# Meta tokens' values as fp32 matmuls in column strips, and gathered rows turned by halves

## The chip, the cores and the metric

The kernel runs on one core of a Trainium2 chip. The metric is the device time of one execution in microseconds, as the median of several runs. Five engines work side by side, each through its own queue in order: TensorE (PE; its weight loads are listed as PEld), VectorE (DVE), ScalarE (ACT), GpSimd (POOL) and SyncE (SP). They order themselves by semaphores. SP, ACT and POOL can issue DMAs.

## What is computed

One layer: a combined projection of 16 meta tokens and 512 tokens, attention of two kinds with the meta tokens as first keys, an output projection, and a mixture of 16 experts with two chosen per token. Cut to what matters here:

```
h = concat(meta_tokens, x)                    # 16 + 512 rows of 1024
proj = rms_norm(h, attn_norm) @ w_in          # queries, keys, values of both kinds of heads
a_out = diff_attention(...)                   # 4 heads, two softmaxes, relative bias
s_out = stick_breaking(q, k, v)               # 8 heads: sigmoids and a running product
h = h + concat(a_out, s_out) @ w_out
xf = rms_norm(h, ffn_norm)
for e in range(16):                           # the kernel gathers the rows that chose expert e
    hdn = silu(xf @ w_gate[e]) * (xf @ w_up[e])
    y = y + comb[:, e:e+1] * (hdn @ w_down[e])
out = rms_norm(h + y, final_norm)[16:]
```

## The kernel before

**Numbers and matmuls.** Weights and activations are split into a high and a low part of type fp32r (`act_hi`, `act_lo`, `w_hi`, `w_lo`), and a product is three matmuls (`mm3`). ACT writes the high part of a weight piece (`split_hi`, L936 in the first part, L1181 in the experts' loop), DVE the low part (`split_lo`, L1267, L1591). A piece is 1 MB of weights; six places (`raw`, `RING`) hold pieces of `w_in` as they land, and SP loads the next one into a place when its old piece has been split (`wait_slot`, `piece_lo`).

**Projection.** It goes in four groups of heads, each with three pieces: values, keys, queries. The list `OUTS` is the order of its outputs in a group: two value blocks `v`, the meta tokens' values `vm`, four key blocks `k`, two query blocks `q`. Each output is a number of steps (`STEPS_OF`; one step of `v`, `k`, `vm` is 6 matmuls, one of `q` is 3). Outputs alternate between the two banks of `PJ`; the next but one waits until its bank is emptied, by ACT for `v` and `vm` (L979, L984), by DVE for `k` and `q` (L1317, L1310). The step `vm` multiplies 128 rows of activations of which only the 16 meta rows are wanted, and ACT copies those 16, scaled by their `rstd`, to `v_meta`.

**The order.** `timeline()` writes one list of events that all engines follow. Group 0 is projected first, and between its values and keys PE replicates `rstd` (`replicate_rstd`, L1779, L1782). Then follow the attention units, 16 each for groups 0 and 1 and 8 each for groups 2 and 3. The steps of the next group (or of the output projection) are spread evenly over a group's units, by their number. A unit of the first kind: PE makes scores for two units (L1824), ACT two sigmoids (L1063, L1064), DVE a scan (L1335), POOL a product (L817), PE transposes the weights (`turn`, L1846, L1850), ACT copies them (L1079, L1081), and PE multiplies them with the values (`mix`, L1864; the last block of each is `v_meta`). In the second kind (L1868) a softmax takes the place of the scan.

**Experts.** After routing, POOL gathers 128 rows for each expert by an indirect DMA (L833) into one of two buffers `xg`; PE keeps itself busy with 60 transposes (L1746), transposes the rows (`turn_rows`, L1993), and after 12 more filling transposes starts the first expert's `gate_up`. ACT copies the transposed rows to the high part in two halves (`xgt_copy`, L1140), DVE subtracts for the low part (`xgt_rest`, L1559). Each expert then takes 6 pieces.

Of the kernel before, what the change touches and what calls it, by code (L numbers as in the profile page):

```python
# [13 lines left out]
P = 128  # L14
D = 1024
KT = D // P
# [64 lines left out]
def projection_outputs():  # L81

    outs = []
    for g in range(4):
        outs += [(g, "v", 0), (g, "v", 1), (g, "vm", 0)]

        outs += [(g, "k", i) for i in range(4)]
        outs += [(g, "q", 0), (g, "q", 1)]
    return outs
# [4 lines left out]
STEPS_OF = {"q": 8, "k": 4, "v": 8, "vm": 4}  # L94
# [121 lines left out]
def hybrid_layer(nc, x, meta_tokens, rel_table, attn_norm, w_in, lambda_q1, lambda_k1, lambda_q2, lambda_k2,  # L216
# [17 lines left out]
    with ExitStack() as ctx:  # L234
# [24 lines left out]
        v_meta = sb("v_meta", [P, 2, 256])  # L259

# [52 lines left out]
        logit_rows = at_slot[:, :, :, :].rearrange("p c t s -> p (c t s)").bitcast(F32)  # L313
        slot_base = sb("slot_base", [P, EXPERTS])
# [103 lines left out]
        proj_act = sem("proj_act")  # L418
        proj_dve = sem("proj_dve")
# [141 lines left out]
        def wait_used(eng, n):  # L561

            if n < IN_PIECES:
                outs_of = [o for o, (g, kind, _) in enumerate(OUTS) if 3 * g + PIECE_OF[kind] == n]
                eng.wait_ge(proj_ps, outs_of[-1] + 1)
            elif n < HEAD_PIECES:
                eng.wait_ge(wout_ps, TT * (n - IN_PIECES + 1))
            else:
                eng.wait_ge(piece_used, 2 * (n - HEAD_PIECES + 1))
# [25 lines left out]
        def _(sp):  # L595
# [13 lines left out]
            def wait_slot(n):  # L609

                if n >= RING:
                    sp.wait_ge(piece_lo, 2 * (n - RING + 1))

# [86 lines left out]
        def _(pool):  # L700
# [144 lines left out]
            gather(tile_tokens[:, 0:1], xg[0], gathered[0])  # L845
            gather(tile_tokens[:, 1:2], xg[1], gathered[1])

            pool.wait_ge(xgt_ps, 1)
# [9 lines left out]
            for s in range(1, EXPERTS):  # L858
                if s + 2 < EXPERTS:

                    pool.wait_ge(xgt_ps, s + 1)
                    gather(tile_tokens[:, s + 2:s + 3], xg[s % 2], gathered[s % 2])
                if s == EXPERTS - 1:

                    pool.wait_ge(piece_lo, 2 * (max(n for n in range(step_piece(EXPERTS, 2)) if slot_of(n) == OF_GAIN) + 1))
                    pool.dma_start(gain[:, :], final_norm.rearrange("(a d) -> a d", a=1).to_broadcast(
                        [P, D])).then_inc(ld_gain_next, 16)
                store_y(s - 1, (s - 1) % 2, s)
# [42 lines left out]
        def _(act):  # L911
# [55 lines left out]
            def empty(o):  # L967
                g, kind, i = OUTS[o]
                if kind not in ON_ACT:
                    return  # L970
                act.wait_ge(proj_ps, o + 1)

                if g >= 2:
                    act.wait_ge(mix_ps, mixes_before(UNITS_OF_GROUP[g - 1]))
                bank = PJ[:, o % 2, :]
                if kind == "v":
                    for a in range(2):
                        t = 2 * i + a
                        ins = act.activation(v[:, g % 2, t, :], bank[:, 256 * a:256 * a + 256], ACT.Copy,  # L979
                                             scale=rstd[:, t:t + 1])  # L980
                else:
                    if g == 0:
                        act.wait_ge(consts, CONSTS)
                    ins = act.activation(v_meta[0:META, g % 2, :], bank[0:META, 0:256], ACT.Copy, scale=rstd[0:META, 4:5])  # L984
                ins.then_inc(proj_act, 1)

# [26 lines left out]
            for ev in EVENTS:  # L1013
                if ev[0] == "step":
# [10 lines left out]
                    if s == STEPS_OF[kind] - 1:  # L1025
                        empty(o)
                elif ev[0] in ("split_sb", "mturn"):
# [17 lines left out]
                elif ev[0] == "score":  # L1045
# [14 lines left out]
                    if sbk:  # L1060
# [3 lines left out]
                        act.activation(work_b[:, u % 2, off:KEYS], z, ACT.Sigmoid).then_inc(score_act, 1)  # L1064
                    else:
# [70 lines left out]
            def xgt_copy(par, at):  # L1136

                act.wait_ge(xgt_ps, at)
                for half in range(2):
                    last = act.activation(xg_t(flat_hi, par)[:, 4 * half:4 * half + 4, :],  # L1140
# [113 lines left out]
        def _(dve):  # L1254
# [31 lines left out]
            split_lo(1)  # L1286

# [12 lines left out]
            def empty(o):  # L1300
# [14 lines left out]
                if (g, i) == (0, 0):  # L1315
                    dve.wait_ge(rep_ok, 1)
                dve.tensor_tensor(k_t[:, g % 2, i // 2, at:at + HALF_KEYS], bank[:, 0:HALF_KEYS],  # L1317
                                  rstd_rep[:, at:at + HALF_KEYS], ALU.mult).then_inc(proj_dve, 1)

# [63 lines left out]
            for ev in EVENTS:  # L1383
                if ev[0] == "step":
# [3 lines left out]
                    if s == STEPS_OF[OUTS[o][1]] - 1:  # L1388
                        empty(o)
                elif ev[0] in ("split_sb", "mturn"):  # L1390
# [19 lines left out]
                elif ev[0] == "score":  # L1410
                    score(ev[1])
                    if ev[1] == 4:
# [267 lines left out]
        def _(pe):  # L1680
# [27 lines left out]
            def step(o, s):  # L1708
# [24 lines left out]
                else:  # L1733

                    for k in (2 * s, 2 * s + 1):
                        last = mm3(bank[:, 0:256], acts(k, slice(0, P)), cols(w, k, slice(0, 256)), k == 0, k == KT - 1)
# [115 lines left out]
            def mix(u):  # L1852
                sbk, head, t = UNITS[u]
                g = group_of(UNITS[u])
                pe.wait_ge(turned_ok, 2 * (u + 1))
                if u >= 2:
                    pe.wait_ge(mix_ok, mixes_before(u))
# [129 lines left out]
            def turn_rows(par, arrived, emptied):  # L1987
# [7 lines left out]
                last.then_inc(xgt_ps, 1)  # L1995
# [31 lines left out]
            def gate_up(s, par, halves, pieces=(0, 1, 2, 3)):  # L2027

                if pieces[0] == 0:
                    pe.wait_ge(xgt_hi, s * 2 + 2)  # L2030
                    pe.wait_ge(xgt_lo, s * 2 + 2)
                for j in pieces:
                    for half in range(2):
# [124 lines left out]
```

## Time and profile before

| | us |
|---|---|
| median of 3 runs (range) | 639.03 (638.76 to 639.65) |
| the profiled execution | 639.81 |
| its span on the core | 638.21 |
| PE busy | 613.2 |
| DVE busy | 449.4 |
| ACT busy | 420.6 |
| POOL busy | 101.9 |
| granted clock of PE, mean | 0.994 |

The profiled execution is the source of every duration below. Its span is the time from the first to the last instruction on the core; 1.60 us of its time lie outside. A busy engine isn't by that the bound: the chain of work follows back from the last instruction which work ended last. Starts and durations are us, the mean in a group ns. A row of the timeline names the start, the duration, the engine, the line, the operation, the tiles and shapes, and in brackets the idle time of the engine before it and what ended that. Matmuls overlap in the pipe, so the price of one is read from start to start.

### The profile page before, as it was taken

The page shows a single profiled execution, that of the slowest core. Times are in us where ns is not written, and L with a number is a line of the kernel's source. Part 1 is how long each engine was busy: PE and PEld are TensorE (multiplying, and loading weights), DVE is VectorE, ACT ScalarE, POOL GpSimd, SP SyncE. Part 2 cuts the span into 40 slices and gives each one's busy share as a digit, 9 for nine tenths or more (in the row PEclk, how much of TensorE's full clock was granted, in tenths as well). Part 3 has the DMA queues.
Part 4 walks back from the last instruction along what each step waited for, and adds up shares of the span by engine and source line. Part 5 has one row for each costly group of instructions (what it writes and reads, how often), then busy time and mean ns, then how long its engine had stood idle before and what let it go on. Part 6 is the DMA issues. An engine that isn't in the chain of part 4 may idle for free.

```text
span 638.2 us, 10695 instructions
## 1 busy us (share of the span) xinstructions
PE 613.2 (96%) x3652; PEld 506.5 (79%) x3652; DVE 449.4 (70%) x630; ACT 420.6 (66%) x752; POOL 101.9 (16%) x157
## 2 busy tenths in 40 slices
PE   7999999999999999999899999999999999999994
PEld 6997897888788877788787888888888888888751
DVE  5433345334444457656868999999999999999946
ACT  6923545454476565556437888888888888888735
POOL 5312322212200000000142110011111111000044
PEclk9999999999999999999999999999999999999998
DMA  8972542201120131019579999999999999999247
GB/s 293 293 257 88 203 165 101 67 1 67 67 67 18 67 114 69 2 62 397 201 211 274 395 399 399 397 398 400 401 400 399 396 396 397 400 400 404 82 150 279
DMA packets 67574, 152.76 MB, mean 239 GB/s; under 512 B 3636, under 2 KB 15964, under 8 KB 67536
## 3 DMA queue, kind: packets, MB, share of 16 engines
q1 hardware_dynamic: 58544, 121.71, 52.8%
q0 software_dynamic: 8976, 30.54, 13.0%
q8 instruction: 24, 0.39, 0.3%
q14 instruction: 14, 0.11, 0.1%
q10 hardware_dynamic: 16, 0.00, 0.0%
HBM read 135.96 MB, written 17.62 MB: 241 GB/s over the span
## 4 chain that ended last, share of the span: by engine, by line
PE 86%; DVE 6%; ACT 4%; issue 2%; DMA 2%; DVEq 0%; POOLq 0%; POOL 0%; ACTq 0%
PE S L1685 13%; PE S L1687 13%; PE S L1686 13%; PE PJ L1685 10%; PE PJ L1687 9%; PE PJ L1686 9%; PE S L1824 4%; PE PJ L1993 2%; PE PO L1864 2%; PE TX L1846 2%; PE PO L1868 2%; PE S L1746 1%; PE S L2123 1%; ACT w_hi L936 1%; PE TX L2000 1%
## 5 line engine op out<-in xcount | busy, mean ns | idle before, releaser
L1685 PE MATMUL S<-w_hi,act_hi 128*128 128x512 f32 x384 | 152.4, 397 | 3.2 <-DVE act_lo L1569 1.1
L1687 PE MATMUL S<-w_hi,act_lo 128*128 128x512 f32 x384 | 149.7, 390 | 0.0
L1686 PE MATMUL S<-w_lo,act_hi 128*128 128x512 f32 x384 | 149.4, 389 | 0.0
L1591 DVE TENSOR_TENSOR w_lo<-raw,w_hi 128x1024 fp32r<-128x1024 f32 x90 | 108.6, 1222 | 7.3 <-ACT w_hi L1181 3.0
L1181 ACT ACTIVATE w_hi<-raw 128x1024 fp32r<-128x1024 f32 x90 | 95.4, 1060 | 19.0 <-PE S L1687 19.0
L1685 PEld LDWEIGHTS S<-w_hi,act_hi 128*128 128x128 f32 x384 | 72.2, 188 | 18.1 <-issue 2.0
L1687 PEld LDWEIGHTS S<-w_hi,act_lo 128*128 128x128 f32 x384 | 72.1, 188 | 15.2
L1686 PEld LDWEIGHTS S<-w_lo,act_hi 128*128 128x128 f32 x384 | 72.2, 188 | 13.9
L1685 PE MATMUL PJ<-w_hi,act_hi 128*128 128x256 f32 (+1 forms) x224 | 75.5, 337 | 0.7 <-DVE w_lo L1267 0.4
L1267 DVE TENSOR_TENSOR w_lo<-raw,w_hi 128x1024 fp32r<-128x1024 f32 x40 | 51.9, 1316 | 25.9 <-ACT w_hi L936 25.6
L1686 PE MATMUL PJ<-w_lo,act_hi 128*128 128x256 f32 (+1 forms) x224 | 70.1, 313 | 0.0
L1687 PE MATMUL PJ<-w_hi,act_lo 128*128 128x256 f32 (+1 forms) x224 | 70.1, 313 | 0.0
L1685 PE MATMUL PJ<-act_hi,w_hi 128*128 128x264 f32 (+1 forms) x192 | 65.8, 342 | 0.0
L1335 DVE TENSOR_TENSOR_SCAN attn_buf<-attn_buf 128x144 f32<-128x144 f32 (+3 forms) x32 | 27.4, 857 | 53.8 <-ACT attn_buf L1063 53.8
L1687 PE MATMUL PJ<-act_hi,w_lo 128*128 128x264 f32 (+1 forms) x192 | 61.6, 321 | 0.0
L1686 PE MATMUL PJ<-act_lo,w_hi 128*128 128x264 f32 (+1 forms) x192 | 61.6, 321 | 0.0
L1181 ACT ACTIVATE w_hi<-attn_buf 128x1024 fp32r<-128x1024 f32 x44 | 46.7, 1062 | 11.1 <-PE S L1687 11.1
L1591 DVE TENSOR_TENSOR w_lo<-attn_buf,w_hi 128x1024 fp32r<-128x1024 f32 x44 | 51.1, 1216 | 0.0
L936 ACT ACTIVATE w_hi<-raw 128x1024 fp32r<-128x1024 f32 x40 | 41.4, 1063 | 13.4 <-PE PJ L1687 9.6
L1685 PEld LDWEIGHTS PJ<-w_hi,act_hi 128*128 128x128 f32 x224 | 42.2, 188 | 9.0 <-issue 5.3
L841 POOL DMA_DIRECT2D slot_rows<-rows x15 | 8.8, 587 | 242.2 <-DVE rows L1576 242.2
L1687 PEld LDWEIGHTS PJ<-w_hi,act_lo 128*128 128x128 f32 x224 | 42.1, 188 | 2.7
(270 smaller groups left out, 1058.7 us busy)
## 6 DMA issues: line engine op xcount, KB each, us to landing
raw<-in_w_down_dram SPq DMA_DIRECT2D x31, 1024.0 KB, 14.6
attn_buf<-in_w_gate_dram SPq DMA_DIRECT2D x16, 1024.0 KB, 14.8
raw<-in_w_in_dram SPq DMA_DIRECT2D x11, 1024.0 KB, 14.5
raw<-in_w_gate_dram SPq DMA_DIRECT2D x9, 1024.0 KB, 13.2
raw<-in_w_up_dram SPq DMA_DIRECT2D x9, 1024.0 KB, 13.0
attn_buf<-in_w_up_dram SPq DMA_DIRECT2D x8, 1024.0 KB, 14.5
v_buf<-in_w_up_dram SPq DMA_DIRECT2D x8, 1024.0 KB, 13.9
slot_rows<-rows POOLq DMA_DIRECT2D x15, 512.0 KB, 7.0
```

The costliest lines, as they stand in the source:

```text
L936: act.activation(w_hi[:, 2 * (n % 2) + half, :], raw_half(n, half), ACT.Copy).then_inc(piece_hi, 1)
L1181: act.activation(w_hi[:, 2 * (n % 2) + half, :], raw_half(m, half), ACT.Copy).then_inc(piece_hi, 1)
L1267: dve.tensor_tensor(w_lo[:, b, :], raw_half(n, half), w_hi[:, b, :].bitcast(F32), ALU.subtract).then_inc(piece_lo, 1)
L1335: dve.tensor_tensor_scan(stick[:, u % 2, off:KEYS][:, ::-1], keep, keep, 1.0, ALU.mult, ALU.bypass).then_inc(stick_ok, 1)
L1591: dve.tensor_tensor(w_lo[:, b, :], raw_half(m, half), w_hi[:, b, :].bitcast(F32), ALU.subtract).then_inc(piece_lo, 1)
L1685: pe.matmul(dst, lh, rh, start=start, stop=False)
L1686: pe.matmul(dst, lh, rl, start=False, stop=False)
L1687: return pe.matmul(dst, ll, rh, start=False, stop=stop)
L1824: last = pe.matmul(score_tile(n + m, t)[:, c], q_t[r:r + HD, g % 2, b, P * t:P * t + P], k_t[r:r + HD, g % 2, b, c], start=True, stop=not ...
L1846: pe.transpose(TX[:, P * b:P * b + P], w[:, META + P * b:META + P * b + P], ident[:, :])
L1864: last = pe.matmul(PO[HD * i:HD * i + HD, 0:P], values[:, c:c + HD], turned[:, i, at], start=(b == 0), stop=(b == t + 1))
L1868: last = pe.matmul(PO[:, 0:P], turned[:, u % 2, at], values[:, c:c + P], start=(b == 0), stop=(b == t + 1))
```

## The change

Three edits to the meta tokens' values. (1) They are computed from `meta_x`, the sum of high and low part of 32 columns of activations as fp32, and from the unsplit piece, in 8 matmuls, one per block of the depth, which write four strips of 32 rows in the bank: four partial sums. `vm` has 2 steps instead of 4. (2) The partial sums must be added across strips: ACT copies the bank to `meta_strips`, issues three DMAs that move strips 1 to 3 to the rows of strip 0 (`move_meta`), and DVE scales and adds them into `v_meta` (`add_meta`, four operations, each waiting for the one before). In group 0 ACT issues them behind the sigmoids of unit 0 and DVE adds behind the scan of unit 1; in the others behind the first and behind the last key block. PE waits for the sum at a group's first mix. (3) In group 0 the step `vm` goes behind the queries. As the unsplit piece is now read by `vm`, SP must also wait for that before it loads the next piece into that place; the split buffers no longer wait for `vm`.

Two edits to the experts: POOL issues the second gather only when the first has landed; and PE reports the transposed rows by halves, so that ACT's copy of a half and PE's first matmuls wait for that half alone.

```diff
     for g in range(4):
-        outs += [(g, "v", 0), (g, "v", 1), (g, "vm", 0)]
+        meta = [(g, "vm", 0)]
+        outs += [(g, "v", 0), (g, "v", 1)] + meta * (g > 0)
         outs += [(g, "k", i) for i in range(4)]
-        outs += [(g, "q", 0), (g, "q", 1)]
+        outs += [(g, "q", 0), (g, "q", 1)] + meta * (g == 0)
-STEPS_OF = {"q": 8, "k": 4, "v": 8, "vm": 4}
+STEPS_OF = {"q": 8, "k": 4, "v": 8, "vm": 2}
+        meta_strips = rows[:, 0, 256:512]
+        meta_parts = rows[0:META, 1:STRIPS, 256:512]
+        meta_x = logit_rows[:, 0:KT * STRIP].rearrange("p (k c) -> p k c", k=KT)
@@ wait_used
-                outs_of = [o for o, (g, kind, _) in enumerate(OUTS) if 3 * g + PIECE_OF[kind] == n]
+                outs_of = [o for o, (g, kind, _) in enumerate(OUTS) if kind != "vm" and 3 * g + PIECE_OF[kind] == n]
@@ SP, wait_slot
                     sp.wait_ge(piece_lo, 2 * (n - RING + 1))
+                    if n - RING < IN_PIECES and (n - RING) % 3 == PIECE_OF["vm"]:
+                        sp.wait_ge(proj_ps, OUTS.index(((n - RING) // 3, "vm", 0)) + 1)
@@ POOL
             gather(tile_tokens[:, 0:1], xg[0], gathered[0])
+            pool.wait_ge(gathered[0], 16)
             gather(tile_tokens[:, 1:2], xg[1], gathered[1])
-            pool.wait_ge(xgt_ps, 1)
+            pool.wait_ge(xgt_ps, 2)
...
-                    pool.wait_ge(xgt_ps, s + 1)
+                    pool.wait_ge(xgt_ps, 2 * (s + 1))
@@ ACT
-                    if g == 0:
-                        act.wait_ge(consts, CONSTS)
-                    ins = act.activation(v_meta[0:META, g % 2, :], bank[0:META, 0:256], ACT.Copy, scale=rstd[0:META, 4:5])
+                    if g > 0:
+                        act.wait_ge(meta_ok, g)
+                    ins = act.activation(meta_strips, bank[:, 0:256], ACT.Copy)
+            def move_meta(g):
+                act.wait_ge(proj_act, emptied_count(OUTS.index((g, "vm", 0))))
+                for i in range(1, STRIPS):
+                    act.dma_start(meta_parts[:, i - 1, :], meta_strips[STRIP * i:STRIP * i + META, :]).then_inc(
+                        meta_moved, 16)
...
                         empty(o)
+                        if g > 0 and (kind, i) == ("k", 0):
+                            move_meta(g)
...
                         act.activation(work_b[:, u % 2, off:KEYS], z, ACT.Sigmoid).then_inc(score_act, 1)
+                        if u == 0:
+                            move_meta(0)
...
             def xgt_copy(par, at):
-                act.wait_ge(xgt_ps, at)
                 for half in range(2):
+                    act.wait_ge(xgt_ps, at * 2 + (half - 1))
@@ DVE
             split_lo(1)
+            dve.wait_ge(turn_lo, 2 * TT + 1)
+            dve.tensor_tensor(meta_x, act_hi[:, :, 0:STRIP].bitcast(F32), act_lo[:, :, 0:STRIP].bitcast(F32),
+                              ALU.add).then_inc(meta_x_ok, 1)
...
+            def add_meta(g):
+                dve.wait_ge(meta_moved, 16 * (STRIPS - 1) * (g + 1))
+                if g == 0:
+                    dve.wait_ge(consts, CONSTS)
+                    dve.wait_ge(rstd_ok, 5)
+                else:
+                    dve.wait_ge(mix_ps, mixes_before(UNITS_OF_GROUP[g - 1]))
+                root = rstd[0:META, 4:5]
+                meta_sum = meta_strips[0:META, :]
+                link(dve.tensor_scalar(meta_sum, meta_sum, root, None, ALU.mult))
+                for i in range(STRIPS - 1):
+                    last = i == STRIPS - 2
+                    ins = dve.scalar_tensor_tensor(out=v_meta[0:META, g % 2, :] if last else meta_sum,
+                                                   in0=meta_parts[:, i, :], scalar=root, in1=meta_sum,
+                                                   op0=ALU.mult, op1=ALU.add)
+                    if not last:
+                        link(ins)
+                ins.then_inc(meta_ok, 1)
...
                         empty(o)
+                        if OUTS[o][0] > 0 and OUTS[o][1:] == ("k", 3):
+                            add_meta(OUTS[o][0])
...
                     score(ev[1])
+                    if ev[1] == 1:
+                        add_meta(0)
@@ PE, step
-                    for k in (2 * s, 2 * s + 1):
-                        last = mm3(bank[:, 0:256], acts(k, slice(0, P)), cols(w, k, slice(0, 256)), k == 0, k == KT - 1)
+                    if o == OUTS.index((0, "vm", 0)) and s == 0:
+                        pe.wait_ge(meta_x_ok, 1)
+                    for k in range(STRIPS * s, STRIPS * s + STRIPS):
+                        at = slice(STRIP * (k % STRIPS), STRIP * (k % STRIPS) + STRIP)
+                        last = pe.matmul(bank[at, 0:256], meta_x[:, k, :], piece_view(n % RING, "in")[:, k, :],
+                                         start=(s == 0), stop=(s == 1))
@@ PE, mix
+                if u in (UNITS_OF_GROUP[g], UNITS_OF_GROUP[g] + 1):
+                    pe.wait_ge(meta_ok, g + 1)
@@ PE, turn_rows
-                last.then_inc(xgt_ps, 1)
+                    if k % 4 == 3:
+                        last.then_inc(xgt_ps, 1)
@@ PE, gate_up
-                if pieces[0] == 0:
-                    pe.wait_ge(xgt_hi, s * 2 + 2)
-                    pe.wait_ge(xgt_lo, s * 2 + 2)
                 for j in pieces:
+                    if j < 2:
+                        pe.wait_ge(xgt_hi, s * 2 + (j + 1))
+                        pe.wait_ge(xgt_lo, s * 2 + (j + 1))
```

## Rows read from the trace of the kernel before

**Rows 1.** The page's part 4: the chain that ended last, by engine.
```profile
PE 86%; DVE 6%; ACT 4%; issue 2%; DMA 2%; DVEq 0%; POOLq 0%; POOL 0%; ACTq 0%
```
**Rows 2.** Windows, the experts' stretch: length, each engine's busy time, clock, DMA, GB/s.
```profile
343.00:600.00 257.00, 256.14 (x1215) 213.14 (x1214) 248.65 (x250) 215.84 (x245) 23.22 (x27) 1.00 1.01 386
```
**Rows 3.** Timeline, PE: first matmul of group 0's meta step, and what follows it.
```profile
26.30 0.38 PE L1685 MATMUL PJ<-w_hi,act_hi 128*128 128x256 f32 x1
...
29.32 0.39 PE L1779 MATMUL S<-ident,rstd 16*128 16x16 f32 x2
```
**Rows 4.** Timeline, PE: the routing logits in four column strips, and the next matmul.
```profile
302.22 0.64 PE L1939 MATMUL PO<-pool_buf,w_logit 128*32 128x128 f32 x16
302.79 0.50 PE L1685 MATMUL PJ<-w_hi,act_hi 128*128 128x512 f32 x1
```
**Rows 5.** Timeline, PE: fp32 scores of two units, side by side in two halves.
```profile
54.40 0.52 PE L1824 MATMUL S<-pool_buf 64*128 64x144 f32 x4 [0.78 <-DVE pool_buf L1310]
...
59.67 0.73 PE L1824 MATMUL S<-pool_buf 64*128 64x272 f32 x4
```
**Rows 6.** Timeline, ACT: the meta tokens' rstd, last of the five.
```profile
28.46 0.20 ACT L923 ACTIVATE rstd<-stat_ln 16x1 f32<-16x1 f32 x1
```
**Rows 7.** Timeline: DMA issues on SP and on ACT, and a DVE product.
```profile
0.97 0.61 ACTq L939 DMA_DIRECT2D attn_buf<-in_attn_norm_dram  x1
2.43 1.51 SPq L601 DMA_DIRECT2D h<-in_x_dram  x3
...
69.89 0.40 DVE L1414 TENSOR_TENSOR w_logit<-w_logit,ffn_col 128x256 f32<-128x256 f32 x1
```
**Rows 8.** Chain in order of time, its first DMA: start, us, what.
```profile
0.97 1.83 DMA attn_buf<-in_attn_norm_dram
```
**Rows 9.** DMA issues: tiles, queue, count, KB each, median us from issue to landing.
```profile
rel_sb<-in_rel_table_dram POOLq DMA_DIRECT2D x1, 0.5 KB, 5.4
```
**Rows 10.** Windows around the hand-over's places in groups 0 and 1.
```profile
57.00:60.00 3.00, 3.00 (x25) 2.75 (x25) 2.40 (x4) 2.45 (x6) 0.86 (x2) 1.00 0.00 0
...
76.00:84.00 8.00, 7.65 (x71) 6.94 (x71) 6.05 (x4) 5.71 (x12) 3.29 (x4) 1.00 0.27 109
```
**Rows 11.** Timeline, units 0 to 2: second sigmoid, two scans, unit 2's transpose.
```profile
56.64 0.28 ACT L1064 ACTIVATE attn_buf<-S 128x144 f32<-128x144 f32 x1
...
59.05 0.45 DVE L1335 TENSOR_TENSOR_SCAN attn_buf<-attn_buf 128x144 f32<-128x144 f32 x1
...
61.09 0.72 DVE L1335 TENSOR_TENSOR_SCAN attn_buf<-attn_buf 128x272 f32<-128x272 f32 x1 [0.48 <-ACT attn_buf L1063]
...
65.42 0.38 PE L1846 MATMUL TX<-ident,attn_buf 128*128 128x128 f32 x2
```
**Rows 12.** Timeline, ACT in group 1: a sigmoid behind idle time, first split of piece 6.
```profile
84.30 0.29 ACT L1063 ACTIVATE attn_buf<-S 128x144 f32<-128x144 f32 x1 [1.39 <-PE S L1829]
...
95.83 1.06 ACT L936 ACTIVATE w_hi<-raw 128x1024 fp32r<-128x1024 f32 x1
```
**Rows 13.** Timeline, start of the first expert.
```profile
324.90 1.04 PE L1993 MATMUL PJ<-ident,pool_buf 128*128 128x128 f32 x8
...
325.98 1.08 ACT L1140 ACTIVATE act_hi<-PJ 128x512 fp32r<-128x512 f32 x2 [7.33 <-PE PJ L1993]
326.61 1.29 DVE L1559 TENSOR_TENSOR act_lo<-PJ,act_hi 128x512 fp32r<-128x512 f32 x2 [2.03 <-ACT act_hi L1140]
...
327.99 0.47 PE L1685 MATMUL S<-w_hi,act_hi 128*128 128x512 f32 x1 [0.74 <-issue]
```
**Rows 14.** Source line L833 in the window of the first gather (issued at 318.35).
```profile
DMA to landing us min/median/max: 5.4/5.4/5.4
```
**Rows 15.** Source line L2035, a wait of PE ahead of each half piece.
```profile
L2035 PEldq EVENT_SEMAPHORE  x128: 51/51/2684, 325.3 to 599.5; - x128
```
**Rows 16.** Windows, slices before the first expert: the granted clock is the seventh number.
```profile
315.80:316.80 1.00, 0.49 (x9) 0.40 (x10) 0.97 (x5) 0.17 (x1) 0.00 (x0) 0.92 0.04 16
...
319.80:320.80 1.00, 1.00 (x10) 1.00 (x9) 0.86 (x5) 0.00 (x0) 0.99 (x1) 0.88 0.57 86
```

More of the change, by code:

```diff
@@ L418, in hybrid_layer @@
         proj_act = sem("proj_act")
+        meta_x_ok = sem("meta_x_ok")
+        meta_moved = sem("meta_moved")
+        meta_ok = sem("meta_ok")
         proj_dve = sem("proj_dve")
```

## The prediction

> **What bounds the kernel now.** I read the page's chain of work first, then the windows, then the timeline around each edited place. PE is 86% of the chain that ended last [rows 1], and in the long expert stretch it is busy 256 of 257 us [rows 2]. So work taken off PE comes off the end time, wherever no other queue then arrives last. The edits touch three places: PE's projection stream (24 matmuls per group for the meta tokens' values), the hand-over of those values through ACT, a DMA and DVE, and the start of the first expert.
>
> **Part 1: the matmuls.** The step "vm" of group 0 runs from 26.30 to 29.32, when the replication of rstd follows [rows 3]: 24 matmuls, 3.0 us, of which I count 2.9 as theirs. After the change it is 8 fp32 matmuls of 32 weight columns and 256 moving columns, four of them side by side in column strips. The trace has the same kind once: the routing logits, 8 fp32 matmuls of 128 columns in four strips (two records each), take PE from 302.22 to 302.79, so 0.57 us with the change to and from ordinary matmuls [rows 4]. The price of more columns is seen on the scores, also fp32 and two side by side: 0.52 us for 144 columns, 0.73 for 272 [rows 5], 0.21 more for 128 more. Two rounds with 128 columns more each are 0.42 more, so 8 strips in one go cost 1.0. In groups 1 to 3 the two steps are parted by other work, so the change of shape is paid twice: 2 x (0.42 + 0.14) = 1.1. Bounds: 0.57, if length counted for nothing, and 3.6 (8 x 0.43 + 0.14), if nothing overlapped; I take 1.1, as the logits' 0.57 could not hold eight matmuls one behind the other. Groups 1 to 3 save 2.9 - 1.1 = 1.8 each, **-5.4**.
>
> **Part 2: group 0's step moved behind the queries.** What followed it, the replication, also needs the meta tokens' rstd, which ACT has ready at 28.66 [rows 6]. PE therefore starts at about 28.7 instead of 29.32 and stands idle from 26.3, some 2.4 us: **-0.6**, not -2.9. At its new place the step lies in the 0.78 us in which PE waited for DVE to empty the last query block (first line of [rows 5]): 1.0 - 0.78 = **+0.2**. If that cover were gone, it would cost its 1.0. The sum act_hi + act_lo (one DVE operation like the 0.40 us product in [rows 7]) falls where DVE waits for the bias matmuls, so nothing; uncovered 0.4.
>
> **Part 3: the hand-over in group 0.** This is the added wait, and I find it the dearest part. ACT issues three DMAs behind unit 0's sigmoids, which end at 56.9 [rows 11]. Three issues on SP's queue took 1.51 us, ACT's only one 0.61 [rows 7]; I take 0.5 each, so everything behind them on ACT slides by 1.5 to 1.8: a half split of weights and unit 1's sigmoids. PE's scores at 59.67 [rows 5] want their tile emptied by these and start some 0.3 late. DVE's half split and its scan of unit 1 come from the same two and slide with them: the scan ended at 59.50 [rows 11], now at 61.2. Behind it DVE stands in the new wait for the DMAs. The third is issued at 58.0. Its landing is bounded by ACT's own DMA on a nearly idle machine, 1.83 [rows 8], and by one of 0.5 KB issued from POOL while weights streamed, 5.4 [rows 9]: at 59.8 to 63.4. The DMA engines moved nothing from 57 to 60 before [rows 10], but the change fills them there: SP is held at piece 6 until this step is done, and then sends three 1 MB pieces at once. So I take 4 us, nearer to the loaded row. Then come four linked DVE operations of some 0.43 (a 256-column product took 0.40 [rows 7]): 1.7. Queued behind them on DVE are a half split (1.1, what lies between the two scans of [rows 11] less the idle time) and the scan of unit 2, at 61.09 before: now 64.0 with the early landing, 66.2 with the late one. With its 0.72 and POOL's product as long again, PE's transpose (65.42 before [rows 11]) follows at 65.5 or 67.7. One step of 0.7 less lies ahead of that transpose in the new order, as 50 steps and not 52 are spread over the 16 units, and 0.1 of the delay is the strips' own; so the hand-over costs 0.7 to 2.9. I take **+1.5**.
> The Trainium skill, DMA: Bandwidth & Descriptors, section "Anatomy of one DMA", gives a nearly constant 2.0 us plus bytes by 436 GB/s for a DMA from POOL, 2.04 us for 16 KB by my estimate. By that the hand-over would cost 0.7 and the forecast be 0.8 earlier; the loaded row above is 2.6 times as long.
>
> **Part 4: the hand-over in groups 1 to 3.** ACT's three issues stand behind the last step of the first key block, DVE's four adds behind the last key block. From 76 to 84 ACT is busy 5.71 of 8 us [rows 10], but right behind that it is idle 1.39 us, waiting for scores [rows 12]. I take +0.1 a group, **+0.3**; bounds 0 and 1.5 a group, if ACT's cover is gone. The adds are wanted only by the next group's first mix, some 12 units later in groups 1 and 2. SP's new waits hold pieces 6, 9, 12 and 15 until their slot's meta step is done. Piece 6 would go out at 54, and its first split was at 95.83 [rows 12], 41 us later; the three others have as much room. Nothing; a piece that came late would cost its lateness.
>
> **Part 5: the first expert.** PE begins to turn the first rows at 324.90, with no wait: 60 filling transposes run till then, and the first gather had landed 5.4 us after 318.35, at 323.75 [rows 13, 14]. So the second gather behind the first brings nothing while the fillers last; it is wanted only behind two pieces of the first expert. Halves do bring something: ACT's copy starts at 325.98 behind all eight transposes, DVE's second subtraction ends at 327.90, and PE's matmul, ready at 327.25, starts at 327.99 [rows 13]. With halves the copy starts four transposes (0.44) earlier and PE needs only the first subtraction, at about 326.7 (325.54 + 0.54 + 0.65): the 0.74 of idle time goes, **-0.7**. Bounds 0 and 0.9. In the later experts the rows are turned long before they are wanted; PE's two added waits there, 51 ns each on its queue [rows 15], make 1.5 over 15 experts if nothing hides them, but 128 such waits leave PE busy 256 of 257 us. Nothing.
>
> **Sum.** -5.4 - 0.6 + 0.2 + 1.5 + 0.3 - 0.7 = -4.7. The profiled execution took 639.81 (span 638.21, 1.60 around it), so its like would take 635.1; it lies 0.78 above the median of 639.03, and on the median's scale the forecast is **634.3**, of itself 633.0 to 635.6.
>
> **Rivals.**
> A, the hand-over is nearly free: DMAs land within 2 us and the first group pays 0.7; the strips cost 0.6 a group rather than 1.1. For it: ACT's 1.83. Against: the three pieces sent just before. -0.8 and 3 x -0.5: 632.0.
> B, the clock falls. The change leaves PE idle from 26.3 to 28.7. Behind a stretch in which PE mostly waited for DVE, the granted clock fell from 2.4 GHz to 1.2: the slices read 0.92 and 0.88 at its two ends [rows 16], which puts it from 316.6 to 320.0. Such a fall in the key projection, which is all PE, costs half of 3.4 us, 1.7: 636.0. For it stands that one fall; against it, that PE works without a pause up to 26.3 and again from 28.7.
> C, the DMAs land late: at 5.4 us and beyond, 2.9 instead of 1.5, and the later groups pay 0.4 each: 636.6.
> D, ACT takes PE's place as the bound around the meta steps of groups 1 to 3. 5.71 + 1.5 us of work in 8 - 1.8 us does not fit [rows 10]; if the idle time behind cannot take it up, each group gives back 1.4 of its 1.8: 638.5, no change.
> E, the strips do not overlap with 256 columns, so the change does not do what it says: 3.6 a group instead of 2.9, and 2.8 behind group 0's queries. 3 x 0.7 + 2.8 + 1.5 + 0.3 - 0.6 - 0.7 = +5.4, 644.4, slower. It decides from 2.25 us for the eight matmuls. For it: only that no row shows strips this wide; the logits' row [rows 4] speaks against it.
>
> **How the numbers follow.** Chances: forecast 0.48, A 0.12, B 0.14, C 0.13, D 0.08, E 0.05. The range leaves out E, most of D and the outer tail of A: 631.5 to 638.0. What this kernel's measurement can tell from no change is about 0.2%, 1.3 us: faster than 637.75 are the forecast, A, B and C, 0.87; D is the same, 0.08; E is slower, 0.05.
>
> **What would show it.** Strips: from the first of a group's eight to the next matmul about 1.0 in group 0, 0.55 a step later. Part 2: the first key matmul 0.6 earlier, clock 1.00 through 26 to 33. Part 3: ACT's queue rows near 57 of 0.5 each, DVE's adds starting near 62, PE waiting at the first mix and the transpose behind it. Part 5: no idle time before the first expert matmul. I am wrong if PE shows waits of over 1 us for ACT around the key blocks of groups 1 to 3, if the adds start after 64, or if the strips start one behind the other.

## The result, and the profile after

The changed kernel takes **638.37 us** (median; 636.85 to 640.32), the kernel before 639.88 beside it: a ratio of 0.9978 (95% interval 0.9968 to 0.9988). That is 1.4 us gained where 4.7 were forecast, and the time lies above the range. (Since the kernel before was slower here than in the prediction's three runs, the ratio put on the prediction's 639.03 gives 637.6, at the range's upper end; the gain is under a third of the forecast either way.) The profiled execution took 637.67, its span is 636.07.

The chain of the changed kernel, by engine, answers to [rows 1], and one window of the experts' stretch to [rows 2] (length, each engine's busy time, clock, DMA share, GB/s):

```profile
PE 87%; DVE 6%; ACT 3%; DMA 2%; issue 2%; SPq 0%; POOL 0%; DVEq 0%; ACTq 0%
...
341.00:598.00 257.00, 256.13 (x1214) 213.03 (x1213) 248.69 (x250) 215.58 (x245) 23.24 (x27) 1.00 1.02 386
```

Nothing changed there, so the difference arose ahead of it. The timeline of PE in the changed kernel, at the places of [rows 3], [rows 5] and [rows 13], and at the first scores of groups 1 to 3:

```profile
28.64 0.36 PE L1830 MATMUL S<-ident,rstd 16*128 16x16 f32 x2 [2.54 <-issue]
28.93 2.05 PE L1833 MATMUL S<-ident,rstd 128*128 128x128 f32 x8
30.63 0.57 PE L1732 MATMUL PJ<-act_hi,w_hi 128*128 128x264 f32 x1
...
54.39 1.07 PE L1786 MATMUL PJ<-raw,at_slot 128*32 128x256 f32 x16
55.39 0.52 PE L1875 MATMUL S<-pool_buf 64*128 64x144 f32 x4
...
66.23 0.44 PE L1917 MATMUL PO<-attn_buf,v_buf 128*64 128x128 f32 x4 [2.04 <-DVE v_meta L1356]
...
76.64 0.64 PE L1786 MATMUL PJ<-raw,at_slot 128*32 128x256 f32 x8
...
116.96 0.52 PE L1875 MATMUL S<-pool_buf 64*128 64x144 f32 x4 [0.24 <-DVE pool_buf L1333]
...
176.28 0.52 PE L1875 MATMUL S<-pool_buf 64*128 64x144 f32 x4 [0.24 <-DVE pool_buf L1333]
...
234.44 0.52 PE L1875 MATMUL S<-pool_buf 64*128 64x144 f32 x4
...
324.02 1.04 PE L2046 MATMUL PJ<-ident,pool_buf 128*128 128x128 f32 x8
...
326.12 0.47 PE L1732 MATMUL S<-w_hi,act_hi 128*128 128x512 f32 x1
```

The strips are what was forecast: 1.00 us from the first of them to the scores. The replication starts at 28.64, as forecast, but its eight matmuls take 2.05 and the first key matmul 0.57. Two idle stretches are new, 2.54 us ahead of the replication and 2.04 ahead of the first mix. Behind each the granted clock falls from 2.4 to 1.2 GHz (windows of the changed kernel; the clock is the seventh number, as in [rows 16]):

```profile
29.00:30.00 1.00, 1.00 (x5) 1.00 (x6) 0.00 (x0) 0.41 (x2) 0.00 (x0) 0.50 0.71 229
30.00:31.00 1.00, 1.00 (x7) 1.00 (x7) 0.00 (x0) 0.00 (x0) 0.00 (x0) 0.50 0.11 38
...
67.00:68.00 1.00, 1.00 (x6) 0.97 (x5) 1.00 (x3) 0.85 (x3) 0.06 (x1) 0.50 0.46 185
68.00:69.00 1.00, 0.70 (x5) 0.40 (x3) 0.47 (x1) 0.00 (x0) 1.00 (x2) 0.50 0.05 17
```

Why PE waited at the first mix is in the hand-over. First the issues on SP's and ACT's queues and the landings (DMA issues of the stretch 54 to 63 us: KB each, median us from issue to landing); then the chain in order of time:

```profile
55.58 3.26 SPq L604 DMA_DIRECT2D raw<-in_w_in_dram  x3
...
56.25 2.10 ACTq L1000 DMA_DIRECT2D rows<-rows  x2
58.37 0.61 ACTq L1000 DMA_DIRECT2D rows<-rows  x1
...
raw<-in_w_in_dram SPq DMA_DIRECT2D x3, 1024.0 KB, 9.2
rows<-rows ACTq DMA_DIRECT2D x3, 16.0 KB, 6.3
```
```profile
58.37 5.82 DMA rows<-rows
...
64.22 0.35 DVE rows L1353
...
66.01 1.21 DVE w_lo L1287
67.22 0.64 DVE attn_buf L1378
...
67.94 1.00 POOL attn_buf L826
...
68.98 0.69 PE TX L1897 x2
```

SP sends its three pieces 0.7 us ahead of ACT's first DMA, and the 16 KB parts land after 6.3 us (median of the three), the last at 64.2. Then everything queues up on DVE: four adds to 66.0, the half split, unit 2's scan, POOL's product, and PE's transpose at 68.98, where [rows 11] had 65.42.

By stages of the profiled executions, from the start of PE's first score matmul in each group, and with the forecast's terms put to the stage in which they fall (us):

| Stage | before | after | difference | forecast |
|---|---|---|---|---|
| start to first score, group 0 | 54.40 | 55.39 | +0.99 | -0.6 + 0.2 = -0.4 |
| group 0 (its hand-over, group 1's strips) | 59.65 | 61.57 | +1.92 | -1.8 + 1.5 + 0.1 = -0.2 |
| group 1 | 61.56 | 59.32 | -2.24 | -1.8 + 0.1 = -1.7 |
| group 2 | 59.77 | 58.16 | -1.61 | -1.8 + 0.1 = -1.7 |
| first score of group 3 to turn of the first rows | 89.52 | 89.58 | +0.06 | 0 |
| turn of the first rows to the first expert matmul | 3.09 | 2.10 | -0.99 | -0.7 |
| the rest | 310.22 | 309.95 | -0.27 | 0 |
| span | 638.21 | 636.07 | -2.14 | -4.7 |

The two stages that hold the two new idle stretches are off by 1.4 and 2.1 us. The others do what was said of them, or somewhat better. So the theory was: **the loss is an idle stretch with its fall of the clock at 29 us, and a late hand-over at 58 us.** Against it stood that the clock falls by itself, that the hand-over is slow by itself, or that the later groups give something back.

### The profile page after: what moved, and what is told of

Its sections match the earlier page's. It is cut to its first block, busy times and chain, and to the rows that moved or that the text cites. A ratio compares the mean times of both kernels' runs of the same rounds, so it can differ in the third digit from the quotient of the medians.

```text
span 636.1 us, 10697 instructions
## 1 busy us (share of the span) xinstructions
PE 610.6 (96%) x3620; PEld 500.6 (79%) x3620; DVE 457.5 (72%) x647; ACT 420.2 (66%) x752; POOL 103.6 (16%) x157
## 4 chain that ended last, share of the span: by engine, by line
PE 87%; DVE 6%; ACT 3%; DMA 2%; issue 2%; SPq 0%; POOL 0%; DVEq 0%; ACTq 0%
PE S L1732 13%; PE S L1734 13%; PE S L1733 13%; PE PJ L1732 9%; PE PJ L1734 8%; PE PJ L1733 8%; PE S L1875 3%; PE PJ L2046 2%; PE S L2177 2%; PE PO L1917 2%; PE TX L1897 2%; PE PO L1921 2%; PE S L1797 1%; DMA h<-in_x_dram 1%; DMA rows<-rows 1%
## 5 line engine op out<-in xcount | busy, mean ns | idle before, releaser
L1732 PE MATMUL PJ<-w_hi,act_hi 128*128 128x256 f32 (+1 forms) x192 | 66.6, 347 | 0.3
L1733 PE MATMUL PJ<-w_lo,act_hi 128*128 128x256 f32 (+1 forms) x192 | 61.6, 321 | 0.0
L1734 PE MATMUL PJ<-w_hi,act_lo 128*128 128x256 f32 (+1 forms) x192 | 61.5, 320 | 0.0
L826 POOL TENSOR_TENSOR attn_buf<-attn_buf 128x144 f32<-128x144 f32 (+3 forms) x32 | 27.1, 847 | 108.6 <-DVE attn_buf L1378 108.6
L1732 PEld LDWEIGHTS PJ<-w_hi,act_hi 128*128 128x128 f32 x192 | 36.6, 190 | 8.2 <-issue 4.5
```

Of the source, the lines that this page charges most:

```text
L826: pool.tensor_tensor(work_a[:, u % 2, off:KEYS], work_b[:, u % 2, off:KEYS], stick[:, u % 2, off + 1:KEYS + 1], ALU.mult).then_inc(weight_ ...
L1732: pe.matmul(dst, lh, rh, start=start, stop=False)
L1733: pe.matmul(dst, lh, rl, start=False, stop=False)
L1734: return pe.matmul(dst, ll, rh, start=False, stop=stop)
```

## The experiments

Each was timed beside the kernel before on the same chip. Since its median moved a little (639.53 to 639.88), comparisons are made by the ratio to it.

**1. Fill the first idle stretch** with transposes that nobody reads.

```diff
             pe.wait_ge(turn_lo, 9)
+            keep_busy(S[:, 0, 0:P], 21)
```

> The changed kernel with 21 filling transposes of TensorE in the idle stretch that the change opened ahead of the replication of rstd (26.1 to 28.6 us). Nothing else differs. Theory (the idle stretch makes the granted clock fall to the 1.2 GHz level for 29.0 to 32.4 us): the fall there is gone, the replication takes 1.1 again in place of 2.0, the first key matmul starts at 29.9 to 30.1 in place of 30.6, score 0 at 53.9 to 54.4 in place of 55.4, and the time is 1.0 to 1.7 us below that of the changed kernel, 636.7 to 637.4. Rival (the fall at 29 us has nothing to do with the idle stretch): it stays where it is and the time stays at 638.4.

Measured: 636.36 us, ratio 0.9953 (0.9937 to 0.9970). PE's timeline and two windows:

```profile
26.71 2.51 PE L1797 MATMUL S<-ident 128*128 128x128 f32 x21
29.15 0.39 PE L1830 MATMUL S<-ident,rstd 16*128 16x16 f32 x2
29.47 1.16 PE L1833 MATMUL S<-ident,rstd 128*128 128x128 f32 x8
30.38 0.37 PE L1732 MATMUL PJ<-act_hi,w_hi 128*128 128x264 f32 x1
...
54.39 0.52 PE L1876 MATMUL S<-pool_buf 64*128 64x144 f32 x4
```
```profile
29.00:30.00 1.00, 1.00 (x9) 0.82 (x7) 0.00 (x0) 0.88 (x3) 0.00 (x0) 1.00 0.50 155
67.00:68.00 1.00, 0.65 (x4) 0.57 (x4) 0.00 (x0) 0.00 (x0) 0.98 (x3) 0.50 0.00 0
```

The fall at 29 us is gone, the one behind the first mix stays. In this execution the rstd came 0.5 us later (replication at 29.15, not 28.64), and yet the scores start 1.0 us earlier (54.39, not 55.39): from the one to the other it is 25.24 us in place of 26.75. The fall costs 1.5 us. The profiled executions below bear this out: the same stretch takes 26.75 and 26.73 us in runs 2 and 4, which leave the idle time as it is, and 25.24 in run 3, which fills it.

**2. Hold SP's three loads** until the hand-over has landed, so that the 16 KB parts have the DMA engines to themselves.

```diff
+                if n == RING:
+                    sp.wait_ge(meta_moved, 16 * (STRIPS - 1))
```

> The changed kernel with the three loads of 1 MB that SP sends at 55.6 us (the pieces of group 2) held back until the nine hand-over DMAs of group 0 (three x 16 queues' worth of signals) have landed. Theory (the hand-over lands late, 5.8 us after its issue, since those loads fill the DMA queues at the same time): the landing falls to 1.9 to 2.5 us, the adds start at 62, right behind the scan before them, in place of 64.2, TensorE no longer waits 2.0 us ahead of the first mix, the fall of the granted clock behind that wait at 66.6 goes too, and the time is 2.5 to 4.0 us below the changed kernel, 634.4 to 635.9. Rival (the landing is slow by itself): the landing stays at 4 us or more and the time within 0.5 us of the changed kernel.

Measured: 633.63 us, ratio 0.9910 (0.9896 to 0.9925), 4.3 us below the changed kernel by the two ratios. The landing in the same stretch, DVE's first add, and the window in which the clock had been at 1.2 GHz:

```profile
rows<-rows ACTq DMA_DIRECT2D x3, 16.0 KB, 2.1
...
61.32 0.32 DVE L1355 TENSOR_SCALAR rows<-rows,rstd 16x256 f32<-16x256 f32 x1
...
67.00:68.00 1.00, 1.00 (x9) 0.86 (x9) 0.00 (x0) 0.00 (x0) 0.61 (x2) 1.00 1.06 416
```

2.1 us in place of 6.3: it was the loads beside it. (The hand-over is three DMAs, not the nine of the expectation.) DVE takes up the adds without a wait and PE has none at the mix. The loads, sent at 59.95 in place of 55.58, cost nobody anything: groups 1 and 2 take 59.34 and 58.16 us, as in the changed kernel. The gain is a little above the 2.5 to 4.0 that were expected.

The Trainium skill (DMA: Bandwidth & Descriptors, "Anatomy of one DMA") gives 2.0 us plus the bytes at 436 GB/s for a DMA from POOL, which makes 2.04 for 16 KB, an estimate by that page; the 2.1 us of these DMAs from ACT agree with it, the 6.3 beside the loads do not. Of queues that are busy at once the Trainium skill says on the same page ("Queues, rings and completion order") that a DMA engine goes from one queue to the next packet by packet. The changed kernel's trace agrees in so far as the small parts, the last of them issued behind all three loads, landed by 64.2, ahead of the second and third load (6.3, 9.2 and 12.5 us from issue to landing).

**3. Both edits at once.**

```diff
+                if n == RING:
+                    sp.wait_ge(meta_moved, 16 * (STRIPS - 1))
...
+            keep_busy(S[:, 0, 0:P], 21)
```

> Both edits at once, the filling transposes and the held loads. If the two losses are separate, their gains add: 3.5 to 5.7 us below the changed kernel, 632.7 to 634.9, which is the time that was predicted for the change. If the fall of the granted clock only moves to another stretch, less: 635 to 637.

Measured: 631.99 us, ratio 0.9884 (0.9867 to 0.9901), 7.4 us below the kernel before. The gains add (1.6 and 4.3 by the ratios to 6.0), so within the intervals the two losses are separate. Its group 0 takes 57.47 us where the changed kernel's takes 61.57.

**4. Fill the second idle stretch** and leave the late landing, to part the wait from the clock.

```diff
+                if u == 1:
+                    keep_busy(PO[:, P:2 * P], 16)
                 if u in (UNITS_OF_GROUP[g], UNITS_OF_GROUP[g] + 1):
                     pe.wait_ge(meta_ok, g + 1)
```

> The changed kernel with 16 filling transposes of TensorE right ahead of the wait of the first mix for the meta tokens' values (idle 64.2 to 66.2 us). The late landing of the hand-over is left as it is, so this parts the wait from what the clock makes of it. Theory (the idle stretch alone brings the granted clock down for 66.6 to 70.0): the wait's end stays at 66.2, the fall is gone, and the time is 1.0 to 1.8 us below the changed kernel's 638.4, 636.6 to 637.4. Rival (what costs is the wait alone, or DVE's chain behind the adds): within 0.5 us of 638.4.

Measured: 637.18 us, ratio 0.9956 (0.9941 to 0.9971), PE's timeline and a window:

```profile
66.29 0.44 PE L1919 MATMUL PO<-attn_buf,v_buf 128*64 128x128 f32 x4 [0.33 <-DVE v_meta L1356]
...
69.13 0.44 PE L1897 MATMUL TX<-ident,attn_buf 128*128 128x128 f32 x2 [1.28 <-POOL attn_buf L826]
```
```profile
67.00:68.00 1.00, 0.85 (x6) 0.64 (x6) 1.00 (x3) 0.85 (x3) 0.00 (x0) 1.00 0.69 280
```

The fall is gone, so the idle stretch had brought it. But the transpose comes no earlier (69.13 for 68.98): PE, now at 2.4 GHz, waits 1.28 us for the product, which hangs on DVE's queue. Group 0 takes 61.08 us, 0.5 less than in the changed kernel; by the ratios it is 1.4, with intervals that overlap. Either is well below the 4.3 that run 2 gave back. So the clock was the smaller part of this loss, and the landing with DVE's queue behind it the larger.

**5. Group 0 the old way**, strips in groups 1 to 3 only.

```diff
+                elif g == 0:
+                    for k in (2 * s, 2 * s + 1):
+                        last = mm3(bank[:, 0:256], acts(k, slice(0, P)), cols(w, k, slice(0, 256)), k == 0, k == KT - 1)
...
-        outs += [(g, "v", 0), (g, "v", 1)] + meta * (g > 0)
+        outs += [(g, "v", 0), (g, "v", 1), (g, "vm", 0)]
```

> The changed kernel, but group 0's values of the meta tokens are made as before: 24 matmuls of fp32r behind the values, scaled by ScalarE straight into place, no hand-over; strips and hand-over stay in groups 1 to 3, and the edits at the first expert stay. By the prediction's own terms: 639.7 before, 2.1 less for the expert edits as they were measured, 5.4 less for three groups of strips, 0.3 more for their hand-over: 632.5, about as fast as the kernel with both losses mended (632.0). Rival (strips in groups 1 to 3 are partly given back, as the hand-over makes ScalarE or VectorE late): 634 to 637.

Measured: 632.12 us, ratio 0.9873 (0.9852 to 0.9894). PE's first scores of group 0 and unit 2's transpose:

```profile
54.74 0.52 PE L1881 MATMUL S<-pool_buf 64*128 64x144 f32 x4 [0.78 <-DVE pool_buf L1339]
...
64.69 0.38 PE L1903 MATMUL TX<-ident,attn_buf 128*128 128x128 f32 x2
```

Three groups of strips with the expert edits bring 8 us, and give nothing back: groups 0 to 2 take 57.42, 59.33 and 57.74 where they took 59.65, 61.56 and 59.77 before, so 2.0 to 2.2 us for a group's strips, its own hand-over included. That the 632.5 of the expectation was met is in part luck: it counted 2.1 for the expert edits, which run 8 puts near 1, and 1.7 for a group. Against the same group 0 the changed kernel's hand-over costs 61.57 - 57.42 = **4.15 us**. Remaking group 0 too, with both losses mended (run 3), is no faster than leaving it as it was.

**6. Group 0's strips early**: behind the values, inside the idle stretch, with the hand-over behind the first key block and the adds behind the last, as in the other groups.

```diff
-                        if g > 0 and (kind, i) == ("k", 0):
+                        if (kind, i) == ("k", 0):
                             move_meta(g)
...
-                        if u == 0:
-                            move_meta(0)
...
-                        if OUTS[o][0] > 0 and OUTS[o][1:] == ("k", 3):
+                        if OUTS[o][1:] == ("k", 3):
                             add_meta(OUTS[o][0])
...
-                    if ev[1] == 1:
-                        add_meta(0)
```

> The changed kernel with group 0's strips put back behind the values (1.0 us, in the idle stretch at 26 us), its hand-over behind the first key block and its adds behind the last one, as in the other groups. SP's loads are not held. The idle stretch shrinks from 2.5 to about 1.5 us. Theory (the two idle stretches and their falls of the clock are the whole loss): neither wait for the hand-over nor fall at 66 is left, 631.5 to 632.5 if 1.5 us of idle time bring no fall at 29 us; 633 to 634 if they do. Rival (the hand-over delays ScalarE ahead of the scores wherever it stands): above 634.5.

Measured: 632.03 us, ratio 0.9881 (0.9859 to 0.9903).

```profile
26.60 1.07 PE L1781 MATMUL PJ<-raw,at_slot 128*32 128x256 f32 x16
29.03 0.39 PE L1825 MATMUL S<-ident,rstd 16*128 16x16 f32 x2 [1.35 <-ACT rstd L932]
29.35 1.16 PE L1828 MATMUL S<-ident,rstd 128*128 128x128 f32 x8
...
rows<-rows ACTq DMA_DIRECT2D x3, 16.0 KB, 5.5
```

The hand-over lands as late as before, 5.5 us beside the weights, and it costs nothing: the last part is issued at 32.0, and DVE comes to the adds at 42.6 and finds it there. Group 0 takes 57.42 us. In the profiled execution 1.35 us of idle time brought no fall.

**7. The same with 11 filling transposes** in those 1.35 us.

```diff
             def replicate_rstd():
+                keep_busy(S[:, 0, 0:P], 11)
```

> Group 0's strips behind the values, its hand-over early, and 11 filling transposes of TensorE (1.2 us) in what is left of the idle stretch, 1.35 us. Theory (the remaining spread of that kernel, 630.7 to 633.2, comes from a fall of the granted clock at 29 us in a part of the executions): the high ones go, the median falls from 632.0 to 631.0 to 631.5. Rival (1.35 us of idle time bring no fall, the spread is of another origin): 632.0 as without the filling.

Measured: 631.58 us (631.41 to 632.12), ratio 0.9875 (0.9860 to 0.9889). The spread is smaller, 0.7 us for 2.5, but the gain of 0.4 lies within the intervals. In run 6 the mean granted clock was 0.995 in the fastest execution and 0.990 and 0.991 in the two slowest, so falls of the clock fit its spread; that they fell at 29 us is not shown.

**8. The first expert.** Both edits alone, on the kernel before, twice; halves alone; the order of the gathers alone; and run 7 without the order.

```diff
             gather(tile_tokens[:, 0:1], xg[0], gathered[0])
+            pool.wait_ge(gathered[0], 16)
             gather(tile_tokens[:, 1:2], xg[1], gathered[1])
```

> The kernel before with only the edits at the first expert: gathered rows by halves, and the second gather behind the first. Theory of the prediction: the 0.74 us of idle TensorE time ahead of the first expert matmul goes, and the later experts keep what they had: 0.7 us below the kernel before. The trace of the changed kernel has a gain of 1.0 there: then 1.0 below. Rival (the semaphore traffic of the halves costs the later experts as much as it saves): no difference.

> The kernel before with the gathered rows by halves alone; both gathers go out together as before. Theory of the prediction (the wait of the second gather for the first brings nothing, since filling transposes hold TensorE until after the first has landed): as fast as with both edits, 637.6 against 639.7 before. Rival (the first gather lands sooner when it has the queues to itself, and this is seen where the granted clock has not fallen and the filling ends early): 638.2 to 639.

> The kernel before with the second gather behind the first alone; rows not by halves. Both edits together came out at 637.6 (2.1 below the kernel before), halves alone at 639.2 (0.4 below). Theory A (the order is worth the difference): 638.0 to 638.5, 1.2 to 1.7 below the kernel before. Theory B (the prediction's: the order is worth nothing, and the two results differ by what executions scatter): 639.4 to 639.9.

> The same kernel as that with both edits at the first expert and nothing else, a second time, beside order alone. Theory A (order and halves add up): 637.5 again, 2.1 below the kernel before. Theory B (the first result was low by scatter): 638.4 to 638.9, 0.7 to 1.1 below.

> The kernel with early strips and the filling, but with both gathers of the first experts sent together, as before; halves stay. Theory A (the order is worth 1.2 to 1.7): 1.2 to 1.7 above the same kernel with the order. Theory B (worth nothing): within 0.4 of it.

| Kernel | median, us | ratio to before | 95% interval |
|---|---|---|---|
| both edits | 637.57 | 0.9967 | 0.9956 to 0.9979 |
| both edits, again | 639.11 | 0.9983 | 0.9968 to 0.9998 |
| halves alone | 639.16 | 0.9987 | 0.9973 to 1.0001 |
| order alone | 639.83 | 1.0006 | 0.9991 to 1.0022 |
| run 7 (with the order) | 631.58 | 0.9875 | 0.9860 to 0.9889 |
| run 7 without the order | 631.33 | 0.9872 | 0.9856 to 0.9888 |

After the first and the third row of this table it looked as though the order were worth over 1 us. The others show no gain from it: order alone is no faster than before, and run 7 is as fast without it. The same kernel with both edits came out 1.0 us slower the second time, with intervals that overlap, so the first result was most likely low by scatter.

Halves are worth about 1 us in the traces: between the turn of the first rows and the first expert matmul lie 3.09 us before, and 2.10 to 2.16 in all twelve profiles with halves. By the ratio halves alone gain 0.8 us, with an interval that just includes no change.

Two things that scatter ahead of the first expert stand in the traces; how much of the medians' scatter is theirs is not shown. One is the granted clock: from group 3's first scores to the turn of the first rows it is 89.5 to 89.7 us where the clock fell on the way, as in the kernel before and in the changed one, and 88.2 to 88.7 where it did not, as in the first profile with both edits (the two profiles with a late gather left out). The other is the first gather. It landed after 5.64 us in that profile, after 7.55 in the second one with both edits, and after 7.83 with the order alone; POOL's own instruction took 1.12, 2.09 and 2.15 us of these. With the order alone PE waited for it 2.94 us behind the end of the filling, and the clock fell behind that wait too: the eight transposes took 1.97 us in place of 1.04 (the chain of that kernel, PE's timeline, then a window):

```profile
318.80 7.83 DMA pool_buf<-normed_rows,tile_tokens
...
326.68 1.97 PE L1994 MATMUL PJ<-ident,pool_buf 128*128 128x128 f32 x8 [2.94 <-DMA pool_buf<-normed_rows,tile_tokens]
...
327.00:328.00 1.00, 1.00 (x6) 1.00 (x5) 0.00 (x0) 0.00 (x0) 0.60 (x1) 0.50 0.00 0
```

## Why the prediction was wrong

**Part 1** held, a little small. The strips took the 1.00 us that was counted in group 0 and 0.57 a step later; a group saved 2.0 to 2.2 rather than 1.8 less 0.1 in run 5, 2.24 and 1.61 in the changed kernel. Most of the surplus in run 5 is the old price: 2.9 was read from group 0, where the 24 matmuls stand together, while group 1's four steps, parted by other work, took 3.20 us in the kernel before (71.66 to 72.48, 72.83 to 74.42 and 75.61 to 76.40). Rival E (no overlap) is out by the timeline, and rival D (ACT as the bound) by groups 1 and 2.

**Part 2 failed** at its step "PE therefore starts at about 28.7 instead of 29.32 and stands idle from 26.3": the start came true, and so did the +0.2 behind the queries (25.24 us from the replication to the scores in run 1, 25.08 before), but the -0.6 did not. The idle stretch brought the granted clock down to 1.2 GHz, and rival B, given 0.14, came in with 1.5 us where it was priced at 1.7 (run 1). What spoke against it in the prediction, that PE works without a pause on both sides, was no reason: run 1 filled the stretch and changed nothing else, and the fall was gone. The one row of its kind, [rows 16], had a fall behind a stretch with little PE work, and it should have been the forecast.

**Part 3 failed** at "So I take 4 us, nearer to the loaded row". The same paragraph had found the three loads that SP sends at that moment; they were the whole matter (run 2), and [rows 9] with its 5.4 was the row for a DMA among loads. The landing measured 5.82 for the last part, beyond the late bound, and the adds began at 64.22, which the prediction had named as a sign of being wrong.

The order of what follows was as worked out, but some sizes were not. ACT's three issues took 2.7 us and not 1.5, yet two of them began ahead of the sigmoids' end, and the half split behind them slid by 1.3 us only, from 2.4 to 3.7 behind the group's first scores. Counted from these scores, the parts had landed after 8.8 us, where 7.6 was taken and 9.0 was the late bound. Then came adds of 1.8 us (1.7 forecast), half split, scan, and a product of 1.0 (0.7 forecast), and PE's transpose 13.6 us behind the scores. In run 5 it stands 9.95 behind them, 1.1 earlier than before, where the prediction counted on 0.7 for the shorter order. So 3.6 us were lost by then, and in all the hand-over cost **4.15 us** where 1.5 was taken and 2.9 was the late bound. The last 0.5 is, by the trace of run 4, the second fall of the clock, which no part or rival contained: the wait for the hand-over was itself an idle stretch of PE. With a prompt landing the hand-over costs next to nothing, as group 0 takes 57.47 us in run 3; the early bound had 0.7.

**Part 4** held: groups 1 and 2 are 2.24 and 1.61 us shorter than before with their hand-overs in them, and SP's delayed pieces cost nothing, even with three of them held longer (run 2). **Part 5** was right in its mechanism, that halves bring something and the order of the gathers nothing; the size was about 1.0, beyond its bound of 0.9. The 0.74 was counted from the modelled end of the filling. From start to start the twelve transposes take 1.23 us where the matmul follows at once (324.89 to 326.12 in the changed kernel), and in the kernel before they began at 325.77, so 0.99 of the time up to 327.99 was free.

**The chances** treated B and C as two cases of which one comes. They came together: 636.0 + 636.6 - 634.3 = 638.3, near the measured 638.37 or, on the prediction's scale, 637.6, and that sum lay outside the range of a forecast that had both mechanisms worked out. That closeness is in part luck: the hand-over cost more than C had it, and strips and halves brought more.

## What to carry to other kernels

When work is taken out from in front of a wait, ask first how long the engine now stands idle there: fill that time, or leave something in it, before the saving is counted. A small DMA had one price alone here and three times that beside loads, so put it where its reader is far away, as run 6 does, or hold the loads; and look for what the change itself starts at that moment. Rivals with separate places are not alternatives: give them a joint case with the sum of their prices.

## What the hardware showed that was not expected

The granted clock fell behind idle stretches of PE of 2.4 to 2.7 us ahead of the replication (three of three profiled executions that had them), of 2.94 us ahead of the turned rows (order alone), and of 1.6 and 2.0 us ahead of the first mix (two of two; with the 1.6, in run 1, it came only in the idle stretch after that, of 1.2 us). It did not fall in the profiled executions with 1.35 us ahead of the replication (run 6) and 1.28 us ahead of unit 2's transpose (run 4), nor where the stretch was filled. Ahead of the first expert, where PE waits 1.4 and 0.3 us with little work between, it fell in 8 of the 14 profiled executions, by waits that look the same in all; why is open.

A DMA of 16 KB between partitions landed after 1.9 to 2.2 us alone and after 5.8 to 6.7 beside three loads of 1 MB. In groups 1 to 3 of the changed kernel the medians are 5.4, 2.2 and 3.9 us, with readers that come later.
